# A hybrid layer on eight cores: a new order of the early phase, the attention phase and the branch phase, with the low parts of the scan's projection and the sums of the two branches on VectorE

**Trace summary.** One profiled execution on the slowest core, in us unless ns is written; L12 is line 12 of the kernel. 1 busy time (PEld: TensorE's weight loads), 2 busy tenths in 40 slices (PEclk: granted clock), 3 DMA queues, 4 the chain that ended last, 5 costly groups with the idle time before them and its releaser, 6 DMA issues.

```text
span 359.2 us, 4552 instructions; the slowest of 8 cores (341.0 to 359.2 us)
## 1 busy us (share of the span) xinstructions
PE 329.6 (92%) x1686; PEld 255.4 (71%) x1686; DVE 214.5 (60%) x444; ACT 172.6 (48%) x324; POOL 19.2 (5%) x17
## 2 busy tenths in 40 slices
PE   4079999999999999999999997999999999899992
PEld 3057877855667676767799885898777888677782
DVE  2562586629366787774546567574477343757744
ACT  3254807776246463633552555534454534743323
POOL 0000000000000000000000101200000000224121
PEclk9658888888888888888889999899999999999998
DMA  7999943456746598000072560036663669667103
GB/s 201 337 320 325 324 140 125 164 204 234 225 131 230 198 288 275 3 0 0 2 234 77 160 213 22 0 115 177 179 189 117 169 216 287 197 174 193 42 0 117
DMA packets 16409, 59.29 MB, mean 165 GB/s; under 512 B 1874, under 2 KB 2052, under 8 KB 16132
## 3 DMA queue, kind: packets, MB, share of 16 engines
q1 hardware_dynamic: 15828, 57.44, 50.8%
q10 hardware_dynamic: 560, 1.57, 1.5%
HBM read 57.95 MB, written 1.05 MB: 164 GB/s over the span
## 4 chain that ended last, share of the span: by engine, by line
PE 71%; DMA 10%; DVE 8%; ACT 5%; POOL 2%; issue 2%; SPq 1%; DVEq 0%; POOLq 0%; ACTq 0%
PE bank L668 16%; PE bank L545 13%; PE bank L547 12%; PE bank L546 12%; PE bank L573 8%; DMA xr_raw<-in_x_rows 5%; DMA w_raw<-in_w_panels 5%; DVE w_lo L1178 2%; ACT w_hi L1565 2%; POOL tmp L524 2%; PE bank L563 1%; PE bank L650 1%; PE bank L604 1%; ACT probs L1712 1%; DVE tmp L1370 1%
## 5 line engine op out<-in xcount | busy, mean ns | idle before, releaser
L1178 DVE TENSOR_TENSOR w_lo<-w_raw,w_hi 128x1024 fp32r<-128x1024 f32 x52 | 63.3, 1246 | 39.7 <-ACT w_hi L1565 39.5
L1565 ACT ACTIVATE w_hi<-w_raw 128x1024 fp32r<-128x1024 f32 x52 | 52.6, 1052 | 10.6 <-DMA w_raw<-in_w_panels 10.6
L545 PE MATMUL bank<-w_hi,h_hi 128*128 128x512 f32 x112 | 45.3, 404 | 0.6 <-DVE w_lo L1178 0.6
L547 PE MATMUL bank<-w_hi,h_lo 128*128 128x512 f32 x112 | 43.7, 390 | 0.0
L546 PE MATMUL bank<-w_lo,h_hi 128*128 128x512 f32 x112 | 43.7, 390 | 0.0
L668 PE MATMUL bank<-xr_raw,kd 128*128 128x512 f32 x64 | 35.0, 699 | 0.0
L545 PEld LDWEIGHTS bank<-w_hi,h_hi 128*128 128x128 f32 x112 | 21.2, 189 | 5.6 <-DVE w_lo L1178 1.0
L547 PEld LDWEIGHTS bank<-w_hi,h_lo 128*128 128x128 f32 x112 | 21.0, 188 | 4.5
L546 PEld LDWEIGHTS bank<-w_lo,h_hi 128*128 128x128 f32 x112 | 21.2, 189 | 3.9
L668 PEld LDWEIGHTS bank<-xr_raw,kd 128*128 128x128 f32 x64 | 13.5, 222 | 14.7 <-issue 14.5
L563 PE MATMUL bank<-tables,xr_raw 128*128 128x128 f32 x48 | 8.9, 347 | 12.7 <-DMA xr_raw<-in_x_rows 12.0
(11 more groups left out here) (257 smaller groups left out, 717.0 us busy)
## 6 DMA issues: line engine op xcount, KB each, us to landing
w_raw<-in_w_panels SPq DMA_DIRECT2D x52, 512.0 KB, 5.8
xr_raw<-in_x_rows SPq DMA_DIRECT2D x12, 512.0 KB, 9.4
gate_tiles<-in_ada_t SPq DMA_DIRECT2D x8, 512.0 KB, 5.2
xt_raw<-in_x_cols SPq DMA_DIRECT2D x7, 512.0 KB, 5.4
ada_shift<-in_ada_t SPq DMA_DIRECT2D x3, 1024.0 KB, 17.9
ada_scale<-in_ada_t SPq DMA_DIRECT2D x2, 1024.0 KB, 13.6
xt_raw_more<-in_x_cols SPq DMA_DIRECT2D x3, 512.0 KB, 4.6
h_raw<-in_x_own SPq DMA_DIRECT2D x1, 1280.0 KB, 5.4
```

The source lines that it names most:

```text
L545: mm(o, a_hi, b_hi, start=start, stop=False)
L547: return mm(o, a_lo, b_hi, start=False, stop=stop)
L1178: V.tensor_tensor(w_lo[:, r], w_raw[:, r], w_hi[:, r].bitcast(F32), ALU.subtract).then_inc(w_ready, 1)
L1565: A(w_hi[:, q % RING], w_raw[:, q % RING], ACT.Copy).then_inc(w_hi_ready, 1)
```

**Timings so far.**

| what | us |
|---|---|
| time, median of 3 runs | 361.87 (361.46 to 363.08) |
| profiled execution, its own time | 360.95 |
| its span on the slowest core (core 6) | 359.2 |
| spans of the 8 cores | 341.0 to 359.2 |
| PE busy on core 6 | 329.6 (92%) |
| DVE busy | 214.5 (60%) |
| ACT busy | 172.6 (48%) |
| POOL busy | 19.2 (5%) |

**Computes.**

```python
h = rms_norm(x, g_norm) * (1.0 + scale) + shift          # scale, shift, gate from silu(c) @ ada_w + ada_b
proj = h @ w_in                                          # 1024 -> 4880 columns
qa, ka, va, ga, qb, kb, vb, gb, za, zm = split_columns(proj)
ya = swa_sink_attention(qa, ka, va, sinks) * silu(ga)    # 8 heads, chunks of 64, window of 2 chunks, ALiBi, sinks
log_alpha = log_sigmoid(za @ w_alpha + b_alpha) / 16
ob = gla_chunk_causal(qb, kb, vb, log_alpha)             # 4 heads, state 64 x 128, decayed from chunk to chunk
yb = rms_norm(ob, g_head) * silu(gb)
merge = sigmoid(zm)
merged = merge[0] * (ya @ w_br_a) + merge[1] * (yb @ w_br_b)
x = x + gate * (merged @ w_out)
return rms_norm(x, final_norm_g)
```

**Patch.** Early phase: the first block's rows are loaded right after the first tables, the key weights come in two halves (four groups of 128 input rows each, with a semaphore each), the second block's rows come before the third tile of the scale, and `keys_plain` of blocks 0 and 1 is cut into parts between the transposes. VectorE makes all low parts of the key weights ahead of the first norms and of the second shift tile; ScalarE makes their high parts earlier. At the start of the scan the parts are in a new order, with the norms of blocks 6 and 7 before those of the core's own blocks, and the transfer of `x_own` later.

Attention: `scan_low` moves from GpSimd to VectorE and its four parts, the scan's results and the splits of the values panel stand in a new order there and on ScalarE.

Branches: the sum of the two branches moves from GpSimd to VectorE, right behind the second term; the transposes of `yb` and of the merged rows come one fill later each; the copy of the gate row is made after the first branch split, and the loads of the residual rows and of the final gain are issued 7 weight quarters later. No arithmetic is left out or added. Unchanged lines are left out below.

```diff
@@ -74,9 +74,9 @@
 EARLY = KEY_LEAD
-SQUARE_ORDER = [*range(EARLY), *range(PREFIX, BLOCKS), *range(EARLY, PREFIX)]
+SQUARE_ORDER = [*range(EARLY + 2), *range(PREFIX, BLOCKS), *range(EARLY + 2, PREFIX)]
 RMS_FIRST = 4
-RMS_ORDER = [2, OWN, *range(KEY_LEAD // 2, OWN)]
+RMS_ORDER = [2, 3, OWN, *range(4, OWN)]
 BLOCK_ORDER = [*range(PREFIX - 1, -1, -1), *range(BLOCKS - 1, PREFIX - 1, -1)]
@@ -303,6 +303,7 @@
     acc_free = [sem(f"acc_free{i}") for i in range(2)]
+    wkz_loaded = [sem(f"wkz_loaded{i}") for i in range(2)]
     scale_loaded = [sem(f"scale_loaded{i}") for i in range(len(ADA_TILES))]
@@ -449,11 +450,12 @@
                 sp.dma_start(gate_tiles[:, GATE_SLOT[j], :], ada_t[16 + j]).then_inc(gate_loaded[j], 16)
             sp.dma_start(tables[:, :TABLES_FIRST], tables_in[:, :TABLES_FIRST]).then_inc(first_loaded, 16)
+            rows(0)
+            sp.dma_start(wkz_raw[:, :4, :], wkz_in[:, :4, :]).then_inc(wkz_loaded[0], 16)
             ada(ada_scale, 1, scale_loaded, 1)
-            sp.dma_start(wkz_raw[:], wkz_in).then_inc(wkz_loaded, 16)
-            rows(0)
+            rows(1)
             ada(ada_scale, 1, scale_loaded, 2)
-            rows(1)
+            sp.dma_start(wkz_raw[:, 4:, :], wkz_in[:, 4:, :]).then_inc(wkz_loaded[1], 16)
             ada(ada_scale, 1, scale_loaded, 3)
             ada(ada_scale, 1, scale_loaded, 4)
             rows(2)
@@ -477,10 +479,10 @@
             cols(9)
-            sp.wait_ge(xr_squared, EARLY + TB)
-            sp.dma_start(h_raw[:], x_own).then_inc(xo_loaded, 16)
             rows(8)
             rows(9)
+            sp.wait_ge(xr_squared, EARLY + 2 + TB)
+            sp.dma_start(h_raw[:], x_own).then_inc(xo_loaded, 16)
             for p in range(3, OWN):
@@ -495,7 +497,7 @@
                 quarter(q)
-                if q == 4 * P_BR[0]:
+                if q == 4 * P_BR[1] + 3:
                     sp.wait_ge(yT_full, 8)
@@ -510,25 +512,6 @@
-            def scan_low(t):
-                pool.wait_ge(gt_hi_ready, t + 1)
-                T(gt_lo[:, 2 * t:2 * t + 2], gt_plain[:, 2 * t:2 * t + 2], gt_hi[:, 2 * t:2 * t + 2].bitcast(F32),
-                  ALU.subtract).then_inc(gt_ready, 1)
-            def merge(g):
-                for branch in range(2):
-                    name = ("br", 2 * g + branch)
-                    pool.wait_ge(acc_free[FILL[name] % 2], freed(name))
-                T(tmp[:, g % 2, :], tmp[:, g % 2, :], tmp2[:], ALU.add).then_inc(m_plain, 1)
-            scan_lows = {("qb", 1): 0, ("ga", 0): 1, ("ga", 1): 2, ("vb", 0): 3}
-            for name in ORDER[BLOCKS:]:
-                if name in scan_lows:
-                    scan_low(scan_lows[name])
-                if name[0] == "br" and name[1] % 2:
-                    merge(name[1] // 2)
@@ -670,7 +653,7 @@
-                pe.wait_ge(rs_ready, 3)
+                pe.wait_ge(rs_ready, RMS_ORDER.index(OWN) + 2)
                 pe.wait_ge(la_ready, 3)
@@ -906,36 +889,43 @@
             pe.wait_ge(first_loaded, 16)
             spread_c()
             block_turn(0)
+            keys_plain(0, (0, 1))
             block_turn(1)
-            for k in range(KB):
+            keys_plain(0, (2, 3))
+            keys_plain(1, range(4))
+            keys_plain(0, (4, 5))
+            keys_plain(1, (4, 5))
+            block_turn(2)
+            for k in (6, 7):
                 keys_plain(0, (k,))
                 keys_plain(1, (k,))
-            block_turn(2)
             block_turn(3)
             keys_plain(2, range(KB))
+            keys_plain(3, range(KB))
             key_shift((0, 1))
             block_turn(4)
-            keys_plain(3, range(KB))
-            key_shift((2, 3))
             keys_plain(4, range(KB))
-            key_shift((4, 5, 6, 7))
+            key_shift((2, 3, 4, 5))
+            key_shift((6, 7))
             block_turn(5)
-            keys_plain(5, range(4))
+            keys_plain(5, range(2))
             pe.wait_ge(consts_loaded, 16 * CONSTS)
             pe.wait_ge(masks_ready, 1)
             za_transpose(0)
+            keys_plain(5, range(2, 5))
+            decay_logits(0)
+            keys_plain(5, range(5, KB))
             za_transpose(1)
-            keys_plain(5, range(4, KB))
-            decay_logits(0)
+            keys(6, range(4))
             decay_logits(1)
-            keys(6)
-            keys(7, range(4))
+            keys(6, range(4, KB))
+            keys(7, range(2))
             decay_sums(0)
-            keys(7, range(4, KB))
             za_transpose(2)
+            keys(7, range(2, KB))
             outer(0)
+            decay_logits(2)
             decay_sums(1)
-            decay_logits(2)
             outer(1)
             outer(2)
             decay_sums(2)
@@ -962,14 +952,14 @@
                 ("zm", 1): [lambda: read_state(1)],
-                ("zm", 2): [lambda: y_transpose(4)],
-                ("zm", 3): [lambda: y_transpose(5)],
-                ("zm", 4): [lambda: y_transpose(6)],
-                ("zm", 5): [lambda: y_transpose(7)],
-                ("zm", 6): [gate_rows],
-                ("br", 2): [lambda: merged_transpose(0)],
-                ("br", 4): [lambda: merged_transpose(1)],
-                ("br", 6): [lambda: merged_transpose(2)],
+                ("zm", 3): [lambda: y_transpose(4)],
+                ("zm", 4): [lambda: y_transpose(5)],
+                ("zm", 5): [lambda: y_transpose(6)],
+                ("zm", 6): [lambda: y_transpose(7)],
+                ("zm", 7): [gate_rows],
+                ("br", 3): [lambda: merged_transpose(0)],
+                ("br", 5): [lambda: merged_transpose(1)],
+                ("br", 7): [lambda: merged_transpose(2)],
                 ("out", 0): [lambda: merged_transpose(3)],
@@ -1097,10 +1087,11 @@
             shift_of(0)
-            key_weights_low(0)
-            key_weights_low(1)
+            for i in range(len(ADA_TILES)):
+                key_weights_low(i)
+            dve.wait_ge(consts_loaded, 16 * CONSTS)
             rms_first()
-            dve.wait_ge(consts_loaded, 16 * CONSTS)
+            shift_of(1)
             dve.wait_ge(w_al_hi_ready, 1)
@@ -1110,10 +1101,6 @@
             V.tensor_scalar(all_r[:], ones[:], 1.0 / 16.0, None, ALU.mult).then_inc(masks_ready, 1)
-            shift_of(1)
-            key_weights_low(2)
-            key_weights_low(3)
-            key_weights_low(4)
             shift_of(2)
@@ -1186,32 +1173,34 @@
                 keys_read(s)
+            low_rank(0)
             cols_low(6)
-            low_rank(0)
+            cols_low(7)
             low_rank(1)
+            log_decay(0)
             rms_pair(2)
...
             keys_read(5)
-            cols_low(7)
-            log_decay(0)
             log_decay(1, lambda: weighted_keys(0))
...
             key_totals(0)
-            rms_pair(OWN)
+            rms_pair(3)
             weighted_keys(1)
-            rms_pair(3)
+            dve.wait_ge(kd_ready, 2)
             log_decay(2, lambda: keys_read(6))
             keys_read(7)
+            rms_pair(OWN)
             cols_low(8)
...
             sum_so_far(2)
-            rms_pair(4)
             for p in range(4, PAIRS + 1):
...
                     cols_low(2 * p + 2)
+                if p == 4:
+                    rms_pair(4)
                 if p < PAIRS:
@@ -1272,6 +1261,12 @@
+            def scan_low(t):
+                dve.wait_ge(gt_hi_ready, t + 1)
+                V.tensor_tensor(gt_lo[:, 2 * t:2 * t + 2], gt_plain[:, 2 * t:2 * t + 2], gt_hi[:, 2 * t:2 * t + 2].bitcast(F32),
+                                ALU.subtract).then_inc(gt_ready, 1)
             def gate(kind, n, order, out_):
@@ -1369,6 +1364,10 @@
                                        ALU.add, ALU.mult).then_inc(frees(("br", n)), 1)
+                if branch:
+                    for m in (n - 1, n):
+                        dve.wait_ge(frees(("br", m)), freed(("br", m)))
+                    V.tensor_tensor(tmp[:, g % 2, :], tmp[:, g % 2, :], tmp2[:], ALU.add).then_inc(m_plain, 1)
@@ -1427,21 +1426,25 @@
             denominators(0)
-            for q in splits_beside("ga", 0)[:3]:
+            scan_result(1)
+            values_panel = splits_beside("ga", 0)
+            for q in values_panel[:3]:
                 w_low(q)
-            scan_result(1)
-            w_low(splits_beside("ga", 0)[3])
             gate("ga", 1, 1, ya[:, 1, :])
             bias_and_max(2)
+            w_low(values_panel[3])
+            scan_low(0)
+            scan_low(1)
             denominators(1)
             scale_and_gate(0)
-            splits(("ga", 1))
             scan_result(2)
             bias_and_max(3)
+            scan_result(3)
+            scan_low(2)
             splits(("vb", 0))
...
             scale_and_gate(1)
-            scan_result(3)
+            scan_low(3)
             denominators(3)
@@ -1466,12 +1469,12 @@
                 splits(("zm", n))
-                if 2 <= n < 6:
-                    y_low(n + 2)
```

(77 more changed lines are left out.)

**Estimate beforehand.** The prediction took TensorE to bound the kernel, so its idle time counts. Its terms summed as 361.9 - 4 - 1 - 1 = 355.9 us; it forecast 355.8 us, range 350 to 360.5 us.

**Outcome.** New time over old: 0.9314, so faster.

| | before | after |
|---|---|---|
| time, us | 361.85 (361.46 to 363.08) | 337.12 (336.43 to 338.56) |
| ratio | | 0.9314, 95% interval 0.9267 to 0.9362 |
| span of the slowest core in the profiled execution | 359.2 (core 6) | 336.7 (core 3) |
| spans of the eight cores | 341.0 to 359.2 | 330.9 to 336.7 |
| lowest mean granted clock of a core | 0.889 | 0.967 |

Before was timed at 361 to 363 us and its profiled execution, at 360.95 us, had two cores at a granted clock of 0.81 for 160 us, while no core had that in any of the four executions of after.

The account below looks back on a forecast made before the run.

Parts of the forecast that it names:

- The base: 361.9 us at a granted clock near 0.8 in the first half: Whole kernel: start from 361.9 us, TensorE busy 329.6 of 359.2 us on the slowest core; only idle time counts.
- The first rows and matmuls earlier: 4 us: Early phase: with rows first and key weights in halves, the first two blocks' 32 matmuls end near 28.5 us, 4 us earlier.
- Hardly a gap after that, so that the 4 us stay: From early phase to attention: VectorE's shift sums keep pace and TensorE has hardly a gap, keeping the 4 us.
- Attention: 1 us: Attention: new order against TensorE's 1.7 us wait for last probabilities, with 2.8 us joining VectorE; about 1 us net gain.
- Branches: 1 us: Branches: sum takes about 0.70 instead of 2.15 us, and later transposes remove 1.1 us of waits; 1 us gain taken.
- The three terms together: 6 us: Whole kernel: early phase 4 us, attention 1 us and branches 1 us, subtracted from 361.9 us to give 355.9 us.
- The strongest other side, about 364 us: Attention and early phase: eight VectorE instructions, 5.6 us, delay work and early gain is lost; about 364 us, slower chance 0.04.

**Why the prediction was wrong.**

The main cause of the measured 24.7 us is the granted clock, not idle time of TensorE that the change fills. In the profiled execution of the kernel before cores 6 and 7 ran at 0.81 from 28 to 188 us, and 6 was the slowest core; core 1 at full clock reached the scan's projection at 217.6 us and core 6 at 233.8, 16.2 us later, and the spans were 341.1 and 359.2 us. When the kernel before ran with a full clock on all cores it took 345.64 us on one chip and 347.0 us on another, so 15 to 16 of the 24.7 us are the clock, and 8.5 to 10 are left for the change. Measured directly, on one chip at full clock, the kernel after took 339.74 us against 347.0, 7.3 us less, a ratio of 0.979; the first comparison gave 0.9314.

- **The base: 361.9 us at a granted clock near 0.8 in the first half, from which only filled idle time is taken off.** This step failed. The prediction saw the low clock in the profile and put what its return would give at nothing, without a reason. None of the kernel after's 8 executions had a low clock, and that is worth 15 to 16 us. Six of the eight cores in the profile before had spans of 341.0 to 344.9 us, and a base taken from them would have led to about 339. Why the clock falls, and whether the change keeps it up, is open: with only the new first 35 us in the old kernel 2 of 7 executions still had cores at 0.887 to 0.912, and with only those 35 us put back in the new kernel none of 6 had. Over all runs the kernels with the rest of the new early part had a low clock in none of 32 executions and those without it in 15 of 47, which is hardly chance, but no trace shows how.
- **The first rows and matmuls earlier: 4 us.** The mechanism is right, the size somewhat too large. The 32 matmuls of the first two blocks were to end 4 us earlier, at 28.5 us, and ended at 30.2 instead of 32.3, the last of them behind the third block's transposes. With this front alone the kernel took 343.24 us against 346.36 at a full clock, 3.1 us less.
- **Hardly a gap after that, so that the 4 us stay.** Wrong. With the whole early part alone the time did not move (ratio 0.9992, 0.9972 to 1.0012). The rest of the early part issues the 1280 KB of `x_own` (the data of the core's own tokens) 5 us later, close ahead of the first gate tiles (weights for the gate vector that VectorE sums in between). On one core of each pair a gate tile lands late (11.34 us after its issue on the slowest), VectorE sums it ahead of the decays, TensorE waits 3.1 us and then runs at a clock of 0.50 in the next 4 us window. With the first two gate tiles loaded ahead, where the queues are nearly empty, the wait was at most 0.3 us on all cores and the time fell from 339.74 to 335.94 us. The step rested on core 6 alone. On the six cores with a full clock TensorE waited 2.3 us for the shift vectors and 1.6 us for the decays in this stretch before the change; at 0.81 it waited for neither. The late tile itself could be read from no core, as TensorE waited for no transfer there before.
- **Attention: 1 us.** The direction was right, the term mis-sized: with the attention part alone in the old kernel the time fell by 3.8 us (ratio 0.9879) and TensorE's stretch from the own projections to the scan's projection on core 1 by 4.3 us. The prediction counted the wait for the last probabilities, 1.7 us, and left out the one for the last low part, which was 0.6 us on core 6 and 2.0 us on five of the eight cores (one of these at 0.81 as well, so it is not the low clock that made it short). It also charged 2.8 us for the low parts on VectorE. VectorE had room, and the engine hardly mattered: with the tasks back on GpSimd, the low parts at 1.28 us each, and the new order kept, this stretch of TensorE took 66.7 or 66.8 us on every core, and 66.5 with them on VectorE. So what helped is the order, in which the scan's results and their low parts come before weight splits that used to stand ahead of them; its pieces were not run apart.
- **Branches: 1 us.** Right direction, too small: with the branch part alone in the old kernel the time fell by 3.2 us (ratio 0.9906). The sum did become 0.69 instead of 2.15 us, but that is not what brought it: with the sum back on GpSimd and the transposes of the merged rows one fill later TensorE went from the first branch matmul to the first output matmul in 23.2 or 23.3 us, as with the sum on VectorE. The prediction also left out the loads of the residual, which had made the next weight quarter land 10.23 us after its issue; with them later no quarter there took over 7.5 us. The later transposes and the later loads were not run apart.
- **The three terms together: 6 us.** That this is near the 7.3 us of the change at a full clock is luck. The early term, 4 us, came to nothing, and the other two, 1 us each, were 3.8 and 3.2 us.
- **The strongest other side, about 364 us**, did not come: the eight new VectorE instructions, 5.5 us in all, delayed nothing that TensorE waited for. The part of it in which the early gain is lost to waits behind transfers did come, in the scan.

On the engines, the Trainium skill, page "GPSIMD Engine Reference", section 3.1, gives an elementwise addition of two tensors on GpSimd as about twice as long as on VectorE. The trace has 1.28 against 0.68 us, 1.9 times, for the low parts, and 2.15 against 0.69 us, 3.1 times, for the sums; together they moved TensorE's time by about 0.2 us.

**What to carry to other kernels.**

Look at the spans and granted clocks of all cores before a single row is priced: if the slowest core is slow by its clock, price a change that fills gaps on the others, because the slow clock can hide waits (here 2.3 and 1.6 us for VectorE's results), and give the clock's return a term or a rival of its own. Then compare a wait over all cores before blaming the clock for a difference: the 0.6 and 2.0 us for one low part stood on cores of both kinds. Work that moves earlier on the compute engines brings the transfers behind it closer together; find what is queued behind the largest one that moves, and load tiles that an engine must take ahead of more urgent work in a stretch where the queues are empty. A slower engine off the path costs next to nothing (here 0.2 us) once its result is asked for later, so try the order before the move.

**What was not expected of the hardware.**

- A granted clock of 0.81 on two cores of a die for 160 us, with the other two cores of the die near 0.98, from executions of one program that in others kept all cores at 0.96 or more; it left under full load.
- The cores of a pair did not share a late transfer evenly. In the kernel after TensorE waited for the low part of the decays 2.1 and 0.2 us on cores 0 and 1, 0.6 and 3.1 on 2 and 3, 2.2 and 0.3 on 4 and 5, 0.3 and 2.2 on 6 and 7: one core of each pair, and not always the same one, since in another execution of the same program it was core 5 and not core 4. The Trainium skill, page "HBM Reference", Specifications, says that the two cores of a domain share its bandwidth; one core of each pair being late is in line with that, and the trace adds that one of them can bear nearly all of the delay.
- A wait of 3.1 us of TensorE cost more than itself: behind it the granted clock was 0.50 (the 1.2 GHz level) from 100 to 104 us and 0.73 on average from 104 to 108. From the start of the split weights to the own projections this core took 92.8 us, and core 1, which waited 0.2 us there and kept a clock of 1.00 from 96 to 108 us, took 88.2.
